# Constant matrices made on the chip, and a bias row spread over the partitions by TensorE

## What was changed

The folding and turning matrices and the ones are no longer loaded: the constants' transfer stops ahead of them, and VectorE makes them in the same places. Of the bias one partition is loaded; a matmul with a row of ones spreads it over the partitions into the PSUM tile `ps_x[1]`, from which VectorE adds it. The bands' matmuls, which write `ps_x[1]` later, wait for that addition.

```diff
@@ -261,6 +261,7 @@
             sem("dot_ok"), sem("gate_ok"), sem("gelu_ok"), sem("add_ok"), sem("fc_ok"))
         iota_ok, nab_ok, dist_ok, oa_ok1, ob_ok, at_ps, oat_ok, ob_used = (
             sem("iota_ok"), sem("nab_ok"), sem("dist_ok"), sem("oa_ok1"), sem("ob_ok"), sem("at_ps"), sem("oat_ok"), sem("ob_used"))
+        fix_ok, dup_ok = sem("fix_ok"), sem("dup_ok")
         obd_ok, acc_ok = sem("obd_ok"), sem("acc_ok")
         drops_ok, drops_ps = sem("drops_ok"), sem("drops_ps")
         sums_ok, use_ok, late_ok = sem("sums_ok"), sem("use_ok"), sem("late_ok")
@@ -292,13 +293,13 @@
                     sp.wait_ge(unit_done, u - RAW + 1)
                 sp.dma_start(w_raw[:, u % RAW].rearrange("p k n -> p (k n)"), wts[u]).then_inc(w_landed[u % RAW], 16)
 
-            sp.dma_start(cst[:, :], const).then_inc(cst_in, 16)
+            sp.dma_start(cst[:, 0:C_FOLD], const[:, 0:C_FOLD]).then_inc(cst_in, 16)
             sp.dma_start(x_fm[:, :, :], x_win).then_inc(x_in, 16)
             for u in range(N_UNITS):
                 load_unit(u)
                 if u == 8:
                     sp.dma_start(sguw[:, :, :], sgu_w).then_inc(mix_in, 16)
-                    sp.dma_start(sgub[:, :, :], sgu_b).then_inc(mix_in, 16)
+                    sp.dma_start(sgub[0:1, :, :], sgu_b[0:1]).then_inc(mix_in, 16)
                     sp.dma_start(bands[:, :, :], band).then_inc(mix_in, 16)
                     sp.dma_start(poolw[:, :, :], pool_w).then_inc(mix_in, 16)
                 if u == FIRST["out"] + 4:
@@ -563,6 +564,7 @@
             act.activation(tab[:, 1], ps_t[0][:, 0:P], ACT.Copy).then_inc(tab_ok, 1)
             gelu_gates(1)
 
+            act.wait_ge(fix_ok, 1)
             act.activation(fsum[:, 6:7], cst[:, C_ONE:C_ONE + 1], ACT.Sqrt)
             for b in range(2):
                 act.wait_ge(fin_ps, b + 1)
@@ -650,8 +652,9 @@
                 dve.wait_ge(sgu_ps, 1)
                 link(dve.tensor_tensor(yb[:, :, :], ps_x[2][:, :].rearrange("p (k t) -> p k t", t=TOK),
                                        gains(C_LNB, NA, gained), ALU.mult))
-                link(dve.tensor_tensor(yb[:, :, :], yb[:, :, :], sgub[:, :, :], ALU.add))
                 dve.wait_ge(sgu_ps, 2)
+                link(dve.tensor_tensor(yb[:, :, :], yb[:, :, :], ps_x[1][:, :].rearrange("p (k t) -> p k t", t=TOK), ALU.add))
+                dve.wait_ge(sgu_ps, 3)
                 link(dve.tensor_tensor(mixed[:, :, :], ps_x[0][:, :].rearrange("p (k t) -> p k t", t=TOK),
                                        gains(C_LNG, NA, gained), ALU.mult))
                 dve.tensor_tensor(mixed[:, :, :], mixed[:, :, :], yb[:, :, :], ALU.add).then_inc(sgu_y, 1)
@@ -826,7 +829,14 @@
 
                 link(dve.scalar_tensor_tensor(twin[:, u], token[:, u], 1.0, kept[:, u], ALU.add, ALU.mult))
 
+
+            dve.memset(ones, 1.0).then_inc(fix_ok, 1)
+            dve.memset(dup_m[0:TOK], 0.0).then_inc(dup_ok, 1)
             dve.wait_ge(cst_in, 16)
+            for c in range(2):
+                dve.tensor_copy(dup_m[TOK:P, c * TOK:(c + 1) * TOK], ident[TOK:P, TOK:P]).then_inc(dup_ok, 1)
+            dve.tensor_tensor(fold_m, ident[:, 0:TOK], ident[:, TOK:P], ALU.add).then_inc(fix_ok, 1)
+            dve.wait_ge(fix_ok, 2)
             dve.wait_ge(x_in, 16)
             for u in range(N_UNITS + TAIL):
                 if u < 4:
@@ -1136,6 +1146,7 @@
                 ins.then_inc(qs_ps, 1)
 
             pe.wait_ge(cst_in, 16)
+            pe.wait_ge(fix_ok, 2)
             for u in range(N_UNITS + TAIL):
                 if u < N_UNITS:
                     unit(u)
@@ -1147,6 +1158,7 @@
                 if u == 4:
 
                     pe.wait_ge(r_ok, 1)
+                    pe.wait_ge(dup_ok, 3)
                     pe.matmul(ps_s[:, 1:2], dup_m, rst[:, R_WIN:R_WIN + 1], start=True, stop=True).then_inc(st_ps, 1)
                 if u - 1 in ENDS and ENDS[u - 1] >= FOLD0:
                     fold(ENDS[u - 1])
@@ -1156,6 +1168,9 @@
                     pe.wait_ge(mix_in, 64)
                     pe.matmul(ps_x[2][:, :], ones, sguw[:, :, :].rearrange("p k t -> p (k t)"),
                               start=True, stop=True).then_inc(sgu_ps, 1)
+
+                    pe.matmul(ps_x[1][:, :], ones[0:1, :], sgub[0:1, :, :].rearrange("p k t -> p (k t)"),
+                              start=True, stop=True).then_inc(sgu_ps, 1)
                     pe.wait_ge(v_norm, 1)
                     for k in range(NA):
                         ins = pe.matmul(ps_x[0][:, k * TOK:(k + 1) * TOK], v_tm[:, k * P:(k + 1) * P], sguw[:, k],
@@ -1163,6 +1178,7 @@
                     ins.then_inc(sgu_ps, 1)
                 if u == 16:
                     pe.wait_ge(y_ok, 4)
+                    pe.wait_ge(sgu_y, 1)
                     for k in range(NA):
                         ins = pe.matmul(ps_x[1][:, k * TOK:(k + 1) * TOK], xp[:, k * P:(k + 1) * P], bands[:, k // 2],
                                         start=True, stop=True)
```

## What the kernel has to compute

```python
def spatial_gating_unit(u, v, ln_g, ln_b, w_s, b_s):
    v = layernorm(v, ln_g, ln_b).reshape(Bn, nblk, SGU_BLOCK, A_HEADS, A_HEAD_DIM)
    ...
    mixed = jnp.einsum('hij,bnjhd->bnihd', w, v) + b_s.T[None, None, :, :, None]
    return u * mixed.reshape(Bn, S, D_A)
...
n = rmsnorm(h, g_mix[l])
proj = n @ w_in[l]
u = jax.nn.gelu(proj[..., :D_A], approximate=False)
v = jax.nn.gelu(proj[..., D_A:2 * D_A], approximate=False)
xp = proj[..., 2 * D_A:]
ya = spatial_gating_unit(u, v, sgu_ln_g[l], sgu_ln_b[l], sgu_w[l], sgu_b[l])
yb = multiscale_pool(xp, pool_w[l], pool_scale[l])
h = h + jnp.concatenate([ya, yb], axis=-1) @ w_out[l]
h = h + memory_cross_attention(h, mem, ...)
idx, gates = peer_retrieve(n, peer_w_query[l], peer_sub_keys[l])
h = h + peer_experts(n, idx, gates, peer_u[l], peer_v[l])
```

## Where the time went without the edit

| | before |
|---|---|
| median of 3 runs | 775.45 us (775.42 to 775.66) |
| profiled execution, its time | 773.53 us |
| profiled execution, span of its slowest core | 771.7 us |
| busy: TensorE, VectorE, ScalarE, GpSimd | 586.6, 338.9, 159.2, 214.6 us |
| bytes by DMA | 255.99 MB, mean 332 GB/s |
| chain of waits: DMA, TensorE, VectorE | 43%, 26%, 24% of the span |

### One profiled run, no edit

The page is one execution under the profiler, slowest core; times in us unless marked ns, Lnnn a source line. Parts: engine busy times, 40 slices in busy tenths (PEclk is TensorE's granted clock), DMA queues, the critical chain, the costliest instruction groups (busy, mean ns, idle before and its releaser), DMA issues.

```text
span 771.7 us, 7597 instructions; the slowest of 8 cores (768.7 to 771.7 us)
## 1 busy us (share of the span) xinstructions
PE 586.6 (76%) x2776; PEld 306.7 (40%) x2776; DVE 338.9 (44%) x868; ACT 159.2 (21%) x424; POOL 214.6 (28%) x137
## 2 busy tenths in 40 slices
PE   3999959888899999988866566451460599998765
PEld 1544524333355654433324345341460443542211
DVE  3011010112012110012568999899999995352101
ACT  0110100102112111002204999210770000000001
POOL 3000000000000000000224468777485974343300
PEclk9999987999999999999978759555556589999998
DMA  8999999999999999999999999999999999999993
GB/s 271 340 340 347 331 339 345 343 345 331 344 341 342 343 333 344 342 344 338 330 346 346 338 326 338 344 342 335 331 347 339 333 333 342 341 325 334 340 343 108
DMA packets 37063, 255.99 MB, mean 332 GB/s; under 512 B 5505, under 2 KB 5633, under 8 KB 6145
## 3 DMA queue, kind: packets, MB, share of 16 engines
q1 hardware_dynamic: 18514, 132.29, 50.5%
q0 software_dynamic: 18432, 122.96, 46.6%
q10 hardware_dynamic: 80, 0.26, 0.2%
HBM read 266.24 MB, written 0.52 MB: 346 GB/s over the span
## 4 chain that ended last, share of the span: by engine, by line
DMA 43%; PE 26%; DVE 24%; issue 2%; POOL 2%; SPq 1%; ACT 0%; POOLq 0%; DVEq 0%
DMA w_raw<-weights 28%; DMA raw_slots<-peer_v,v_idx 12%; DVE raw_slots L941 11%; PE ps_g L1039 7%; PE ps_g L1053 7%; DVE z_slot L941 4%; PE ps_g L1313 4%; DMA raw_slots<-peer_u,idx 3%; PE ps_t L1063 2%; PE ps_x L1113 2%; PE ps_s L1093 2%; DVE ps_x L776 1%; DVE hgd_slot L941 1%; DVE ob_c L749 1%; POOL raw_slots L351 1%
## 5 line engine op out<-in xcount | busy, mean ns | idle before, releaser
L1053 PE MATMUL ps_g<-w_raw,op 128*64 128x512 f32 x512 | 125.2, 617 | 23.5 <-DMA w_raw<-weights 22.5
L346 POOL DMA_INDIRECT z_slot<-peer_u,idx x18 | 34.8, 1931 | 381.1 <-DVE idx L727 365.0
L941 DVE SCALAR_TENSOR_TENSOR raw_slots<-raw_slots,n 128x2048 f32<-128x2048 f32 x41 | 92.6, 2284 | 2.9 <-DMA raw_slots<-peer_u,idx 2.7
L346 POOL DMA_INDIRECT raw_slots<-peer_u,idx x41 | 77.4, 1888 | 24.5 <-DVE raw_slots L941 14.0
L1313 PE MATMUL ps_g<-raw_slots,foldc 128*64 128x512 f32 x288 | 68.2, 606 | 10.6 <-DMA raw_slots<-peer_v,v_idx 10.5
L1053 PEld LDWEIGHTS ps_g<-w_raw,op 128*64 128x64 f32 x512 | 34.1, 139 | 83.4 <-issue 51.7
L1039 PE MATMUL ps_g<-w_raw,xg 128*128 128x512 f32 x128 | 57.8, 611 | 12.2 <-DMA w_raw<-weights 12.2
L351 POOL DMA_INDIRECT raw_slots<-peer_v,v_idx x40 | 50.3, 1258 | 51.7 <-PE ps_g L1313 32.7
L1063 PEld LDWEIGHTS ps_t<-cst,ysb 128*128 128x128 f32 x304 | 37.6, 194 | 32.8 <-issue 30.5
L605 DVE TENSOR_TENSOR h<-h,ps_t 128x256 f32<-128x256 f32 x8 | 3.4, 421 | 101.7 <-PE ps_t L1063 101.7
L1053 PE MATMUL ps_g<-w_raw,hgd 128*64 128x512 f32 x128 | 34.7, 665 | 15.8 <-DMA w_raw<-weights 15.7
(11 more groups left out here) (242 smaller groups left out, 816.9 us busy)
## 6 DMA issues: line engine op xcount, KB each, us to landing
w_raw<-weights SPq DMA_DIRECT2D x120, 1024.0 KB, 33.2
memf<-mem_f SPq DMA_DIRECT2D x1, 2048.0 KB, 38.0
x_fm<-x_win SPq DMA_DIRECT2D x1, 1024.0 KB, 6.9
poolw<-pool_w SPq DMA_DIRECT2D x1, 1024.0 KB, 26.5
keyf<-keys SPq DMA_DIRECT2D x1, 1024.0 KB, 26.8
raw_slots<-peer_u,idx POOLq DMA_INDIRECT x41, 25.4
raw_slots<-peer_v,v_idx POOLq DMA_INDIRECT x40, 22.7
z_slot<-peer_u,idx POOLq DMA_INDIRECT x18, 21.5
```

The costliest lines, as they stand in the source:

```text
L346: pool.indirect_dma_start(slot[n % SLOTS], None, peer_u, bass.IndirectOffsetOnAxis(ap=idx[:, i, k:k + 1], axis=0)).then_inc(rows_in[n % SL ...
L941: dve.scalar_tensor_tensor(rows, rows, 1.0, n3[:, :], ALU.mult, ALU.mult, accum_out=dots[:, i, k:k + 1]).then_inc(dot_ok, 1)
L1053: ins = pe.matmul(bank[half, :], a, w, start=j == 0 and n < 2, stop=last and n >= 2)
```

## Expected

The prediction took the kernel as bound by its transfers almost from end to end; 0.48 us at the start plus 0.77 us in the weight stream made 1.25, taken as 1.3 us, giving 774.15 us (0.17% less), range 773.2 to 775.4 us.

## Measured

The kernel needs nearly the same time, 0.19% less.

| | before | after |
|---|---|---|
| median of 20 executions, us | 774.79 | 773.70 |
| ratio after to before, 95% interval | | 0.9981 (0.9973 to 0.9989) |
| profiled execution, its time, us | 773.53 | 774.25 |
| span of its slowest core, us | 771.7 | 772.5 |
| bytes by DMA, MB | 255.99 | 255.54 |

The kernel is 0.19% faster (0.11% to 0.27%), which is 1.5 us (0.9 to 2.1 us) of 774.8. The ratio leaves out four of the 40 executions, in which one die ran at a lower clock and the time was 19 to 25 us longer, so it is not the ratio of the two medians.

The account below looks back on a forecast made before the run.

Parts of the forecast that it names:

- That bytes taken from the queue shorten the kernel by their own time: Transfer queue: each weight transfer waits behind another, so 0.424 MB removed at 340 GB/s saves 1.25 us.
- a forecast of 0.77 us: Weight stream: loading 254 of the 256 KB of the bias less saves this time at 340 GB/s.
- That the constants give 0.48 us at the start: Start, ahead of x: 160 of 276 KB of constants removed save 0.48 us at 340 GB/s.
- the vector engine's wait for x: Start: the vector engine stands idle until x lands at 8.26 us, where the constants' 0.48 us was expected.
- That small pieces cost somewhat more than their bytes: Removed constants and bias: small pieces per partition may cost more than their bytes, so 1.3 us was taken for 1.25.
- That the added work lies beside the stream: Matrices done before x lands; broadcast matmul 1.02 us, vector add 0.69 us as before; the transfer queue does not empty.
- four weight units behind the gated sum: Second wait, for the gated sum before the bands: it comes four weight units after that sum.
- The way in which the time could have ended higher: First 70 us: TensorE sets pace, 1.02 us matmul delays buffers, queue runs dry; about 776.5 us; slower by over 0.2%: 0.07.

## Afterwards

### Why the prediction was right

**Main cause.** The kernel is 1.5 us faster (0.9 to 2.1 us) because bytes were taken out of a transfer queue that is full from 12 us to shortly before the end. Clear of the scatter is the bias's part: with 254 KB less of the bias in mid-stream, and the constants loaded whole, the kernel took 1.6 us less (0.7 to 2.6); with only the constants cut it took 0.2 us less, which cannot be told from nothing. What shows the mechanism: 2.10 MB of useless loads behind the eighth weight unit made the changed kernel 6.7 us slower (5.5 to 7.8) in short rows and 5.8 us (4.7 to 6.8) in rows of 8 KB, where their bytes at 340 GB/s are 6.2 us; and the rate did not give way, with 338.6 and 339.1 GB/s between 60 and 300 us, as means of eight cores, for 338.8 and 339.3 GB/s in two runs on that chip that added no transfers there. The time also followed the rate from one set of runs to another: the kernel before took 774.8 us where it moved 340.1 GB/s, and 777.0 and 778.3 us in the two sets of runs in which variants of the changed kernel moved 338.6 to 339.3 GB/s, 0.2 to 0.5% in both; three sets support this but do not prove it. The Trainium skill, in "HBM Reference", section "Specifications (TRN2)", states that each of the two cores that share a memory gets about 358 GB/s when both stream. The traces agree nearly: the pages of the profile show 346 GB/s read over the span before the change and 345 GB/s after it.

**That bytes taken from the queue shorten the kernel by their own time** was the first step of the forecast, and it held for the bias in the way it works; its size is known only roughly. Loading one row of it and nothing else of the change gave 1.6 us (0.7 to 2.6) for a forecast of 0.77 us, and an eighth of what eight more loads cost is 0.8 us. The middle of that run is twice the forecast, and its interval reaches down to it; that a removed bias is worth more than its bytes is not shown.

**That the constants give 0.48 us at the start** was the weakest term. The forecast took the vector engine's wait for x as a sign that the start is bound by the same queue. It is not: in the first 12 us the DMA engines of single cores are 0.77 to 0.85 busy, before and after, x is there 8.5 us after the start in the changed kernel for 8.6 us before as means of eight cores, with single cores from 7.6 to 10.0 us (8.4 for 8.6 us over all traces with cut and with whole constants), and the first matmul comes at 12.1 us for 12.0. Bytes removed where the queue is not full partly leave a hole: by an estimate from what seven traces had moved at 12 and at 20 us, about 0.10 of the 0.164 MB were replaced, worth 0.3 us. With the constants' part alone the kernel took 0.2 us less, in an interval from 1.0 us less to 0.6 us more. That run does not tell 0.3 us from 0.48 us, nor from nothing; the division of the 1.5 us between the two parts stays open to about that much.

**That small pieces cost somewhat more than their bytes**, for which the forecast added 0.05 us, was neither borne out nor refuted: the same 2.10 MB added cost 6.7 us in rows of 2 KB against 5.8 us in rows of 8 KB, with about 1 us of uncertainty on each.

**That the added work lies beside the stream** held. The spreading matmul took 1.12 us (forecast 1.02), the vector engine waited 0.36 us for it, and the matrices were made 4.3 us before x was there. The forecast put the bands four weight units behind the gated sum; the code has five, and in the trace the sum is done at 64.9 us and the bands start at 79.0 us, so this wait cost nothing. The way in which the time could have ended higher, TensorE setting the pace of the first 70 us and holding back buffers, was tried by doing the matmul nine times: the first two stages then ended 13.8 us later on the same core, the transfers stayed 0.96 to 1.03 busy, and the value stage ended at 308.3 us for 309.3 us. At the very end that run is divided (ratio 0.9991, 0.9948 to 1.0035): three executions took no longer than the changed kernel would there, and three took 3 us more, each with a pair of cores at a lower granted clock. So the way is closed for a single matmul, with which the bias's part alone is faster, but not for nine in every execution.

**The sum**, 0.17% forecast and 0.19% measured, came out although one term was probably too large; the interval of 0.9 to 2.1 us holds both the 1.25 us by bytes and the 1.1 us that remain when the start counts 0.3. That it agrees so closely is in part luck: by the middles of the two separate runs, 1.6 and 0.2 us, the bias gave more than its 0.77 and the constants less than their 0.48, and the two misses cancel.

### What to carry to other kernels

Where the DMA share is 1.00 in every stretch, cost a change in bytes over the sustained rate. A microsecond of work on an engine with buffers ahead of it did not come back here, even though the chain of waits ran through that engine, so one could trade a load for a matmul; with nine such matmuls three of six executions were 3 us longer, so the room has an end. Look at the first microseconds apart: if the share is below 1 there, cutting bytes of a transfer may buy less than their time. And to see 0.2% when single executions scatter by 0.4%, enlarge the suspected cost eight times and divide, but see that nothing else, like the time to issue, is enlarged with it.

### What the hardware showed beside that

TensorE's clock fell during a series of matmuls on one row. In the changed kernel, with one such matmul, the granted clock is 1.00 (2.4 GHz) from 50 to 90 us on all eight cores. With nine in a row it went to 0.50 (1.2 GHz) on all eight, at some moment between 62 and 70 us, and was back at 1.00 by 84 us, although TensorE is recorded as busy without a gap before and meanwhile (6.00 of 6.00 us). One half of such a matmul took 587 ns at first and 1056 ns at the end of the series, and the matmuls with full rows right behind it began at the low clock. The series is not the only place where this happens. Without any such matmul, in the kernel before as after, five of the eight cores went to 0.50 between 26 and 36 us, during or right behind 32 matmuls with one column each (the squares of x, 3.6 to 4.8 us), with TensorE again recorded as busy without a gap; the other three kept 1.00 there. And in the run with the bias's part alone one core of eight fell to 0.50 from 64 to 66 us, behind a single one-row matmul and 16 matmuls of 64 columns. What sets it off is open.
